# Weight loads of three pieces from the fourth piece on, in a one-layer decoder on eight cores

### What is the reference?

```python
def swiglu_ffn(x, w_gate_up, w_down):
    g, u = jnp.split(x @ w_gate_up, 2, axis=-1)
    return (jax.nn.silu(g) * u) @ w_down

# y = swa_sink_attention: softmax(q k^T * scale - slope * dist) with a sink, times v,
# over a window of 128 keys, with q, k, v = split(x @ w_in) and a final @ w_out
x = layer_norm(DEEPNORM_ALPHA * x + y, ln_g[i, 0], ln_b[i, 0])
x = layer_norm(DEEPNORM_ALPHA * x + swiglu_ffn(x, ffn_w_gate_up[i], ffn_w_down[i]), ln_g[i, 1], ln_b[i, 1])
```

### Which lines change?

Before, loads 0 to 17 have two pieces each (pieces 0 to 35), then come 34 loads of three (36 to 137), 11 loads of two (138 to 159), four singles (160 to 163) and the eight end pieces singly. After, load 0 has two pieces (0 and 1), load 1 has one (2), then 52 loads of three run from piece 3 to 158, and 159 to 171 come singly. All threes begin at a place of the ring that is a multiple of three.

```diff
 def loads_of(stream):
     loads, i = [], 0
-    near_end = len(stream) - sum(p.kind == "e" for p in stream) - SINGLES
-    ff_start = sum(p.kind in ("kv", "q", "o") for p in stream)
-    bound_again = near_end - 22
+    singles = len(stream) - sum(p.kind == "e" for p in stream) - SINGLES
     while i < len(stream):
-        if ff_start <= i < bound_again:
+        if i == 0:
+            count = 2
+        elif i < WIDE:
+            count = WIDE - i
+        elif i + WIDE <= singles:
             count = WIDE
         else:
-            count = 1 if i >= near_end else 2
+            count = 1
         loads.append(Load(i, count))
         i += count
     return loads
```

### Where does the old version spend its time?

How to read it: one execution, slowest core, us unless ns; L and a number is a source line. 1 busy time by engine, 2 the same in 40 slices (tenths; PEclk the granted TensorE clock), 3 DMA queues, 4 the chain that set the end, 5 groups by cost and what they waited for, 6 DMA issues and landing times.

```text
span 543.7 us, 4137 instructions; the slowest of 8 cores (540.4 to 543.7 us)
## 1 busy us (share of the span) xinstructions
PE 406.5 (75%) x1824; PEld 148.3 (27%) x1824; DVE 35.9 (7%) x115; ACT 32.2 (6%) x81; POOL 23.8 (4%) x42
## 2 busy tenths in 40 slices
PE   0999989985858686766867586677759668685785
PEld 0343434522212241321322222222213123131231
DVE  0201133204000000000000000000000000000003
ACT  0000122300010000000000000000000000000010
POOL 3850000000000000000000000000000000000000
PEclk9999999998898898879978978898799789888899
DMA  8999999999999999999999999999999999999994
GB/s 234 338 336 331 331 330 331 332 338 336 340 340 332 333 336 340 345 327 338 342 338 342 338 339 335 338 341 338 344 330 338 338 321 350 324 336 329 327 324 163
DMA packets 11545, 178.66 MB, mean 329 GB/s; under 512 B 1284, under 2 KB 1540, under 8 KB 2824
## 3 DMA queue, kind: packets, MB, share of 16 engines
q1 hardware_dynamic: 11232, 177.27, 96.9%
q10 hardware_dynamic: 296, 1.13, 0.8%
HBM read 177.87 MB, written 0.52 MB: 328 GB/s over the span
## 4 chain that ended last, share of the span: by engine, by line
DMA 98%; DVE 1%; issue 0%; PE 0%; SPq 0%; DVEq 0%
DMA raw<-in_w_rows 98%; PE ps L624 0%; DVE y_row L558 0%; DVE y_row L545 0%; DVEq L142 0%; SPq L287 0%; SPq L277 0%; DVE stats L490 0%; DVE meanvar L493 0%; SPq L289 0%; DVE stats L479 0%; DVE rstd L499 0%
## 5 line engine op out<-in xcount | busy, mean ns | idle before, releaser
L602 PE MATMUL ps<-raw,x1t 128*64 128x512 f32 x704 | 202.0, 727 | 94.2 <-DMA raw<-in_w_rows 93.5
L602 PEld LDWEIGHTS ps<-raw,x1t 128*64 128x64 f32 x704 | 56.5, 162 | 225.4 <-DMA raw<-in_w_rows 118.3
L612 PE MATMUL ps<-raw,hm 128*64 128x384 f32 (+2 forms) x480 | 77.8, 468 | 14.2 <-DMA raw<-in_w_rows 14.2
L612 PEld LDWEIGHTS ps<-raw,hm 128*64 128x64 f32 x480 | 34.0, 144 | 68.0 <-issue 52.2
L612 PE MATMUL ps<-raw,o_cols 128*64 128x512 f32 x128 | 30.0, 599 | 4.1 <-DMA raw<-in_w_rows 4.1
L523 DVE TENSOR_TENSOR hm<-sg,ps 128x256 f32<-128x256 f32 x11 | 4.6, 422 | 381.2 <-ACT sg L385 381.2
L602 PE MATMUL ps<-raw,head 128*64 128x512 f32 x128 | 29.4, 598 | 0.0
L378 ACT ACTIVATE gu_rows<-ps 128x512 f32<-128x512 f32 x11 | 6.6, 597 | 357.1 <-PE ps L602 357.1
L318 POOL TENSOR_SCALAR bias<-head 64x192 f32<-64x192 f32 x32 | 21.9, 684 | 10.2 <-DMA head<-in_head 7.6
L587 PE MATMUL ps<-raw 128*128 128x512 f32 x32 | 17.3, 689 | 0.0
L721 PE MATMUL ps<-y_row,pick 4*128 4x512 f32 x8 | 7.2, 1069 | 12.7 <-DMA y_row<-in_ln 12.7
(11 more groups left out here) (77 smaller groups left out, 108.1 us busy)
## 6 DMA issues: line engine op xcount, KB each, us to landing
raw<-in_w_rows SPq DMA_DIRECT2D x34, 3072.0 KB, 18.7
raw<-in_w_rows SPq DMA_DIRECT2D x29, 2048.0 KB, 12.5
raw<-in_w_rows SPq DMA_DIRECT2D x4, 1024.0 KB, 10.4
raw<-in_w_rows SPq DMA_DIRECT2D x4, 512.0 KB, 11.5
raw<-in_w_rows SPq DMA_DIRECT2D x2, 768.0 KB, 11.7
raw<-in_x_halo ACTq DMA_DIRECT2D x1, 1024.0 KB, 11.0
head<-in_head SPq DMA_DIRECT2D x1, 632.0 KB, 9.6
raw<-in_w_rows SPq DMA_DIRECT2D x2, 256.0 KB, 11.0
```

Source lines behind the costliest of these rows:

```text
L602: step = nc.tensor.matmul(ps[half(h), bank, :], lhs(piece.part, b), slot[:, columns(2 * b + h)], start=first, stop=last)
L612: step = nc.tensor.matmul(ps[half(h), bank, 0:width], lhs, slot[:, cols], start=first, stop=last)
```

### How fast was the old version?

| what | number |
| --- | --- |
| time, median of 3 | 533.94 us |
| span of the profiled execution, slowest core | 543.7 us (cores: 540.4 to 543.7) |
| TensorE busy | 406.5 us (75%) |
| DMA in the chain that ended last | 98% |
| bytes, mean rate | 178.66 MB, 329 GB/s |
| loads: 3072 KB, 2048 KB, 1024 KB | x34, x29, x4; median 18.7, 12.5, 10.4 us from issue to landing |
| rate at 50 to 65 and 95 to 110 us (loads of two) | 334 and 333 GB/s |
| rate at 125 to 225, 225 to 325, 325 to 425 us (loads of three) | 337, 338, 338 GB/s |
| rate at 440 to 455, 455 to 470, 470 to 485 us (loads of two) | 342, 323, 335 GB/s |

### Faster or slower?

The edit hardly moved the run time (+0.37%).

The change made the kernel slower. Over five runs each, 535.96 us after (535.41 to 536.59) stands against 534.21 us before (533.45 to 535.27): a ratio of 1.0037, 95% interval 1.0026 to 1.0048, or 1.75 us between the medians (the quotient of the medians alone is 1.0033). I had forecast 532.2 us.

The account below looks back on a forecast made before the run. The prediction took the transfer of the weights to bound the kernel. Its sum was a gain of 1.7 us from larger loads, with the 1.5 us lag at the end absorbed, for 532.2 us, between 530.4 and 534.3 us.

Parts of the forecast that it names:

- What bounds the kernel: Whole kernel: transfer of the weights bounds it, with TensorE waiting for loads, 94.2 us of idle time in gate/up matmuls.
- the 18 places: Ring of pieces: with six in flight, its places allow TensorE to lag 12 pieces, more than it does.
- The gain of larger loads: 33 early and 21 late pieces, moved in threes instead of pairs, save 1.4 us by chain prices; 1.7 us taken.
- The grain at the end: Last three lets TensorE begin only when all has landed; done with piece 159 about 1.5 us later, lag absorbed.
- TensorE's lag: Behind the last three: about 1.5 us, absorbed before the last singles, as TensorE idled 7.2 us of 15 late.
- The start: As load 0 lands, a single piece rather than a pair is in flight: a chance of half a microsecond's gap.
- The other side: Shared memory sets the rate, larger loads give nothing, 1.5 us lag reaches last matmuls: 535.4 us; slower by over 0.2%: 0.08.

### Why was the prediction wrong?

The kernel became slower, 535.96 us against 534.21 us (ratio 1.0037, 1.0026 to 1.0048), where I forecast 532.2 us, between 530.4 and 534.3. The main cause is the hand-over from the last load of three to the single loads. The rule for what may be in flight (at most four pieces here) holds back the load of piece 160 until 156-158 has landed, and then only piece 159 is in flight, where it was two pieces before. Making just those two loads (156-158, 159) in the otherwise unchanged kernel took 536.18 us, 1.0040 of before. Turning just those two back into pairs in the changed kernel took 534.30 us, 1.0010.

- **What bounds the kernel.** The prediction said the weight transfers do, almost from start to end. That was right. After the change TensorE still idled 83.1 us in its gate/up matmuls waiting for loads, and SyncE waited 1.0 us in all for TensorE on the slowest core, so time lost by the DMA engines near 498 us reached the end. The claim that TensorE would not lag too far for the 18 places held by the same number.

- **The gain of larger loads, 1.4 to 1.7 us.** This term, 1.7 us in the sum, was wrong; no timed run shows a gain. I took 3.163 and 3.156 us a piece with pairs against 3.135 with threes, from different stretches of one execution, and read 0.02 us as the effect of the size. In another execution, also from different stretches, threes took 3.05 us a piece and pairs 3.03. The same pieces in both forms, between kernels: the early ones moved at 342 to 344 GB/s either way, the late ones at 346 in threes and 344 in pairs. That is worth at most 0.4 us on the 21 late pieces (an estimate: 21 x 3.04 us x 2 / 345), too little to show in the times. The kernel with threes from piece 3 to 137 and the pairs of before behind them took 534.55 us, 1.0008 of before (0.9999 to 1.0017). With threes from piece 3 to 155 it took 534.30 us, 1.0010 (1.0000 to 1.0020). Neither is a gain. The execution from which I read the prices was also one of a steady 338 GB/s where the others moved 345.

- **The grain at the end.** The prediction asked what the last load of three does to TensorE, 1.5 us of lag, and held that idle time absorbs it. It did not ask what that load does to the queue behind it, and so put that at nothing. This is the step that failed, and with the missing gain it makes up the error. I had looked for just such a gap at the start, where one piece is in flight as load 0 lands, priced at half a microsecond, and did not carry the same count to piece 160. There, from 490 to 500 us, the DMA share was 0.77 on the slowest core and 0.79 to 0.91 on the others. Over the eight cores the mean rate in that window was 292 GB/s (289, 292, 279, 311, 276, 270, 310, 308) against 345 in the stretch before: (345 - 292) / 345 x 10 us = 1.5 us, most of the 1.75 us measured. With the two pairs back it was 335, a loss of 0.3 us. On some cores the gap runs past 500 us. Over 490 to 510 us the mean was 308 GB/s, a loss of 2.2 us, and 336 with the two pairs back, a loss of 0.6 us. These are 1.6 us apart, much as the two times are (535.96 and 534.30 us).

- **Why one piece does not cover it.** At the slowest core SyncE issued piece 160 at 497.31 us, as the load of three landed. By then only 0.22 MB of the 1.05 MB of piece 159 had still to move. If the pieces move in order, the data of the three had ended (1.05 - 0.22) MB at 346 GB/s = 2.4 us before its landing was seen, an estimate. The new data began about 2.2 us after the issue. An estimate from both: 4.6 us x 346 GB/s = 1.6 MB must be in flight behind the load that is waited for. One piece is less, two pieces, 2.1 MB, are more. On core 1 the new data began only 0.9 us after the issue, so the need differs from core to core. The Trainium skill, in "DMA: Bandwidth & Descriptors", section "Anatomy of one DMA — SWDGE (gpsimd) path", gives a fixed cost of about 2.0 us per transfer on that path, most of it between the last byte and the semaphore. These loads are issued by SyncE, another path, but the 2.4 us seen here between data and landing is of that size. The Trainium skill, in the same page's section "Latency and other measured facts", gives about 0.6 us to the first byte for the path of SyncE; here the trace showed 2.2 us on the slowest core and 0.9 us on core 1, and these numbers decide.

- **TensorE's lag.** The prediction held that about 1.5 us of lag behind the last three would be absorbed. Right as far as it went: behind the last landing the slowest core has 1.98 us of matmuls after the change, the same as before it. With the large loads kept and only the wait of the single loads relaxed to six pieces in flight, the DMA share near 498 us rose to 0.93 to 0.97 and the time fell to 534.87 us, 1.0020 of before (1.0011 to 1.0029). So most of the loss was never lag. In that kernel too 1.98 us of matmuls follow the last landing on the slowest core, so no lag of TensorE shows at its end either. Whether anything but noise stands between its 1.0020 and the 1.0010 with two pairs in place is open, as the intervals overlap.

- **The start.** A gap of half a microsecond, where only piece 2 is in flight, was named as a chance. It shows as 312 to 315 GB/s between 20 and 30 us on one core of each pair, but it is not the main cause. With pairs at the start the kernel still took 536.25 us (1.0044), and with the start gap closed by six pieces in flight it took 536.68 us (1.0052). Why closing it brought nothing is open: in that profile the rate from 490 to 500 us, with the gap there left in, was lower still, 283 GB/s over the eight cores against 292 after the change.

- **The other side.** My way to a slower result was no gain plus 1.5 us of lag, 535.4 us. Its first half was true; its second half had the wrong mechanism. That 535.4 us lies near the 535.96 us measured is chance.

### What carries over to other kernels?

When load sizes change, go through the list of loads and write beside each how many bytes are still in flight when it is issued. A large load followed by small ones under a limit on the total can leave the queue thin at the hand-over. In this kernel, bound by its transfers, that one place cost some 1.5 us of 534; the like place at the start cost nothing that the times show. A difference of less than 1% in the rate between two stretches of one execution was no price for load size here: it takes the same pieces moved in both forms, timed.

### What did the runs show of the hardware?

- With all eight cores loading, the data of a new load began 2.2 us after SyncE's issue on core 5 and 0.9 us on core 1 (one place of one trace). On core 5 the landing of the load before was seen some 2.4 us after its data had moved (an estimate from 0.83 MB at 346 GB/s).
- Rows of 16 KB and of 24 KB per partition moved at nearly the same rate: the same early pieces at 342 to 344 GB/s a core in either form, the same late pieces at 344 and 346, with four and six such pieces in flight.
- With one piece in flight at the early hand-over, neighbouring cores ran unlike: core 0 moved 315 GB/s between 20 and 30 us, core 1 moved 354. With six allowed there they moved 347 and 351.
